# A decoder layer's router fed with residual rows in place of normed rows

## The edit

The transposes read `x_rows` and wait for the residual adds; the order on TensorE is new. The second norm's weights are loaded a second time, as one value for each of 128 partitions and 8 chunks, and VectorE multiplies them into `wr` ahead of its first attention pass. The bias is loaded to all partitions, and the one-row product is gone. VectorE computes each tile's logits as product times inverse root plus bias, the last tile's from another bank. The normed rows are still written and stored for the experts. ScalarE evicts the transposed rows of a tile before it takes that tile's root.

```diff
-        br = sb("br", [1, ROUTES])
+        br, gain2_c = sb("br", [P, ROUTES]), sb("gain2_c", [P, KC])
...
+        def logit_bank(t):
+
+            return (bank[7], bank[2])[t == TILES - 1][:, t * ROUTES:(t + 1) * ROUTES]
...
-            sp.dma_start(br[:, :], b_route).then_inc(small_in, 16)
+            sp.dma_start(br[:, :], b_route[0, :].partition_broadcast(P)).then_inc(small_in, 16)
+            sp.dma_start(gain2_c[:, :], gain2.rearrange("(c p) -> p c", p=P), allow_slow_non_contiguous=True).then_inc(small_in, 16)
             sp.dma_start(wo, w_out.rearrange("p (c n) -> p c n", c=PAIRS)).then_inc(wo_in, 16)
...
-            def turn_h2(t):
-                pe.wait_ge(h2_ready, t + 1)
+            def turn_x1(t):
                 for c in range(KC):
-                    if c % 4 == 0 and t:
-                        pe.wait_ge(h2T_ready, 2 * t - 1 + c // 4)
-                    mm = pe.transpose(S[c // 4][:, (c % 4) * P:(c % 4 + 1) * P], h2_rows[:, t, c * P:(c + 1) * P], ident[:, :])
+                    if c % 4 == 0:
+                        pe.wait_ge(x1_ready, FILLS[-1] + 2 * t + c // 4 + 1)
+                        if t:
+                            pe.wait_ge(h2T_ready, 2 * t - 1 + c // 4)
+                    mm = pe.transpose(S[c // 4][:, (c % 4) * P:(c % 4 + 1) * P], x_rows[:, t, c * P:(c + 1) * P], ident[:, :])
...
             def route(t):
-                o = bank[2][:, t * ROUTES:(t + 1) * ROUTES]
-                pe.matmul(o, ones[0:1, :], br[:, :], start=True, stop=False)
+                o = logit_bank(t)
...
-                    mm = pe.matmul(o, h2T[:, t % 2, c, :], wr[:, c, :], start=False, stop=(c == KC - 1))
+                    mm = pe.matmul(o, h2T[:, t % 2, c, :], wr[:, c, :], start=(c == 0), stop=(c == KC - 1))
...
             mix(first, first + 4)
-            for t in range(TILES):
-                if t + 2 < TILES:
-                    mix(first + 2 * t + 4, first + 2 * t + 6)
-                turn_h2(t)
-                route(t)
+            turn_x1(0)
+            mix(first + 4, first + 6)
+            pe.wait_ge(wr_ready, 1)
+            route(0)
+            turn_x1(1)
+            mix(first + 6, first + 8)
+            route(1)
+            turn_x1(2)
+            turn_x1(3)
+            route(2)
+            route(3)
...
             for t in range(TILES):
                 act.wait_ge(x1_ready, FILLS[-1] + 2 * t + 2)
                 act.activation(h2_rows[:, t, :], x_rows[:, t, :], ACT.Square, accum_out=ss[:, t:t + 1]).then_inc(squares_done, 1)
+                evac_h2T(t)
                 root(var[:, t:t + 1], rs[:, t:t + 1], lambda: act.wait_ge(root_in, 8 + t), root_ready)
-                if t:
-                    evac_h2T(t - 1)
-            evac_h2T(TILES - 1)
...
+            dve.wait_ge(small_in, 64)
+            dve.tensor_tensor(wr[:, :, :], wr[:, :, :], gain2_c[:, :].unsqueeze(2).to_broadcast([P, KC, ROUTES]),
+                              ALU.mult).then_inc(wr_ready, 1)
 
             with dve.Fori(0, SOFT_PAIRS) as n:
...
+            add_mixed(FILLS[-1], FILLS[-1] + 4)
+            for t in range(TILES):
+                norm_rows(t)
+                if t + 2 < TILES:
+                    add_mixed(FILLS[-1] + 2 * t + 4, FILLS[-1] + 2 * t + 6)
...
-            dve.wait_ge(routed, TILES)
             dve.wait_ge(consts_ready, 4)
-            own.mark(dve.tensor_copy(logits[:, :, :], bank[2][:, 0:TILES * ROUTES].rearrange("p (t n) -> p t n", t=TILES)))
...
+            dve.wait_ge(routed, TILES - 1)
+            for t in range(TILES):
+                if t == TILES - 1:
+                    dve.wait_ge(routed, TILES)
+                own.mark(dve.scalar_tensor_tensor(out=logits[:, t, :], in0=logit_bank(t),
+                                                  scalar=rs[:, t:t + 1], in1=br[:, :], op0=ALU.mult, op1=ALU.add))
```

More of the change, by code:

```diff
@@ L241, in decoder_layer @@
         mixed, x1_ready, h2_ready, h2_stored = sem("mixed"), sem("x1_ready"), sem("h2_ready"), sem("h2_stored")
-        turned2, h2T_ready, routed = sem("turned2"), sem("h2T_ready"), sem("routed")
+        turned2, h2T_ready, routed, wr_ready = sem("turned2"), sem("h2T_ready"), sem("routed"), sem("wr_ready")
         gate_in, gate_out = sem("gate_in"), sem("gate_out")
@@ L661, in route @@
                         pe.wait_ge(h2T_ready, 2 * t + 1 + c // 4)
-                    mm = pe.matmul(o, h2T[:, t % 2, c, :], wr[:, c, :], start=False, stop=(c == KC - 1))
+                    mm = pe.matmul(o, h2T[:, t % 2, c, :], wr[:, c, :], start=(c == 0), stop=(c == KC - 1))
                 mm.then_inc(routed, 1)
-            pe.wait_ge(small_in, 48)
             first = FILLS[-1]
             mix(first, first + 4)
-            for t in range(TILES):
-                if t + 2 < TILES:
-                    mix(first + 2 * t + 4, first + 2 * t + 6)
-                turn_h2(t)
-                route(t)
+            turn_x1(0)
[9 more added lines that the diff above has]
+            route(3)
             pe.wait_ge(member_ready, 1)
@@ L853, in _ @@
                 act.wait_ge(wo_in, 16)
-                act.wait_ge(small_in, 48)
+                act.wait_ge(small_in, 64)
                 scale_wo(n)
@@ L1176, in _, with norm_rows @@
             add_mixed(FILLS[4] + 1, FILLS[5])
-            for t in range(TILES):
-                add_mixed(FILLS[-1] + 2 * t, FILLS[-1] + 2 * t + 2)
+            def norm_rows(t):
                 dve.wait_ge(squares_done, TILES + t + 1)
@@ L1196, in best @@
                 own.step(dve.tensor_copy(idx_f[:, lo:lo + TILES, :], top_i[:, lo:lo + TILES, 0:2]))
-            dve.wait_ge(routed, TILES)
             dve.wait_ge(consts_ready, 4)
-            own.mark(dve.tensor_copy(logits[:, :, :], bank[2][:, 0:TILES * ROUTES].rearrange("p (t n) -> p t n", t=TILES)))
-            own.step(dve.tensor_copy(pad[:, 0:TILES, 0:GROUPS],
-                                     bank[2][:, 0:TILES * ROUTES].rearrange("p (t n) -> p t n", t=TILES)[:, :, 0:GROUPS]))
+            dve.wait_ge(routed, TILES - 1)
[4 more added lines that the diff above has]
+                                                  scalar=rs[:, t:t + 1], in1=br[:, :], op0=ALU.mult, op1=ALU.add))
+            own.wait()
+            own.step(dve.tensor_copy(pad[:, 0:TILES, 0:GROUPS], logits[:, :, 0:GROUPS]))
             best(0)
```

## The program it belongs to

```python
x = mixer_sublayer(x, ln1_g[l], w_in[l], mix_norm_g[l], w_out[l])
x = x + hierarchical_moe(rms_norm(x, ln2_g[l]), w_group_router[l], b_group_router[l],
                         w_expert_router[l], b_expert_router[l],
                         w_gate[l], w_up[l], w_down[l])

def rms_norm(x, g):
    y = xf * lax.rsqrt(jnp.mean(xf * xf, axis=-1, keepdims=True) + NORM_EPS)
    return (y * g)

def hierarchical_moe(h, w_gr, b_gr, w_er, b_er, w_gate, w_up, w_down):
    g_prob = jax.nn.softmax(hf @ w_gr + b_gr, axis=-1)
    g_w, g_idx = lax.top_k(g_prob, 1)
    e_logits = jnp.einsum('bsd,gde->bsge', hf, w_er) + b_er
    e_logits = jnp.einsum('bsge,bsg->bse', e_logits, g_onehot)
    e_val, e_idx = lax.top_k(e_logits, MOE_TOPK)
    ...
```

## Baseline

| | |
|---|---|
| median of 3 runs | 565.3 us (563.14 to 565.53) |
| the profiled execution's own time | 565.25 us |
| its span in the profile | 563.5 us |
| TensorE matmuls busy | 486.8 us (86%) |
| VectorE busy | 315.1 us (56%) |
| ScalarE busy | 237.0 us (42%) |
| granted TensorE clock, 320 to 324 us | 1.00 |
| granted TensorE clock, 328 to 349 us | 0.50 |
| main hardware DMA queue, whole span | 11,234 packets, 79.26 MB, 36.8% of 16 engines' span |
| eight transposes of a tile (L652), at full and at half clock | 1.04 us, 1.95 us |
| last pair of residual adds (L1136) | starts 323.43 us, takes 1.40 us |
| output weights: issued at 36.15 us, from issue to landing | 14.0 us |

### Profiler output for the unedited kernel

The page is one execution under the profiler, slowest core; times in us unless marked ns, Lnnn a source line. Parts: engine busy times, 40 slices in busy tenths (PEclk is TensorE's granted clock), DMA queues, the critical chain, the costliest instruction groups (busy, mean ns, idle before and its releaser), DMA issues.

```text
span 563.5 us, 6650 instructions
## 1 busy us (share of the span) xinstructions
PE 486.8 (86%) x2070; PEld 325.7 (58%) x2070; DVE 315.1 (56%) x689; ACT 237.0 (42%) x492; POOL 99.6 (18%) x154
## 2 busy tenths in 40 slices
PE   1699999999999999998999981789999999999400
PEld 1577776777777778563554570556667666666100
DVE  3956556474746431334123637278687787786277
ACT  4435463553546581523100423155464464564132
POOL 2010000000000000000000001306446446355202
PEclk9999999999999996999999965699999999999955
DMA  7259221221212110050022090368879899720173
GB/s 261 97 194 407 92 74 47 92 85 37 74 37 74 38 37 1 0 224 0 1 110 115 19 379 15 115 237 361 347 285 410 316 359 375 304 105 34 38 293 149
DMA packets 16436, 87.88 MB, mean 156 GB/s; under 512 B 4514, under 2 KB 4642, under 8 KB 11682
## 3 DMA queue, kind: packets, MB, share of 16 engines
q1 hardware_dynamic: 11234, 79.26, 36.8%
q0 software_dynamic: 5184, 8.40, 4.3%
HBM read 85.55 MB, written 12.58 MB: 174 GB/s over the span
## 4 chain that ended last, share of the span: by engine, by line
PE 79%; DVE 10%; ACT 3%; DMA 3%; issue 2%; POOLq 0%; SPq 0%; POOL 0%; DVEq 0%; ACTq 0%
PE bank L472 25%; PE bank L741 9%; PE bank L604 7%; PE bank L716 5%; PE bank L721 4%; PE bank L723 4%; PE bank L722 4%; PE bank L497 3%; PE bank L574 3%; PE bank L701 3%; PE bank L508 3%; PE bank L529 2%; DVE x_rows L1329 2%; PE bank L518 2%; PE bank L586 2%
## 5 line engine op out<-in xcount | busy, mean ns | idle before, releaser
L604 PE MATMUL bank<-mixer_w,o_all 128*128 128x512 f32 x128 | 56.5, 596 | 1.8 <-DVE x_rows L1136 1.8
L472 PE MATMUL bank<-hT_high,w_qv_high 128*128 128x512 f32 x128 | 52.8, 412 | 1.7 <-DVE hT_low L1046 1.6
L472 PE MATMUL bank<-hT_low,w_qv_high 128*128 128x512 f32 x128 | 50.5, 395 | 0.0
L472 PE MATMUL bank<-hT_high,w_qv_low 128*128 128x512 f32 x128 | 50.4, 394 | 0.0
L831 ACT ACTIVATE attn<-attn,neg_max 128x128 f32<-128x128 f32 (+3 forms) x48 | 26.6, 558 | 48.7 <-DVE neg_max L1077 48.5
L741 PE MATMUL bank<-set,front 128*128 128x512 f32 x96 | 43.1, 592 | 0.0
L1289 DVE TENSOR_TENSOR gu_low<-set,gu_high 128x1024 fp32r<-128x1024 f32 x36 | 41.8, 1217 | 1.4 <-ACT gu_high L943 1.4
L604 PEld LDWEIGHTS bank<-mixer_w,o_all 128*128 128x128 f32 x128 | 23.9, 190 | 31.4 <-issue 28.4
L1030 DVE TENSOR_TENSOR w_qv_low<-w_raw,w_qv_high 128x1024 fp32r<-128x1024 f32 x16 | 19.6, 1223 | 39.7 <-ACT w_qv_high L787 39.7
L943 ACT ACTIVATE gu_high<-set 128x1024 fp32r<-128x1024 f32 x36 | 35.3, 1047 | 8.5 <-issue 8.5
L721 PE MATMUL bank<-gu_high,xT_high 128*128 128x512 f32 x96 | 38.8, 404 | 0.0
(11 more groups left out here) (207 smaller groups left out, 983.8 us busy)
## 6 DMA issues: line engine op xcount, KB each, us to landing
set<-w_expert SPq DMA_DIRECT2D x12, 2048.0 KB, 10.7
w_raw<-w_qkv SPq DMA_DIRECT2D x24, 512.0 KB, 3.5
set<-w_expert SPq DMA_DIRECT2D x12, 1024.0 KB, 11.2
attn<-w_expert SPq DMA_DIRECT2D x4, 2048.0 KB, 9.8
mixer_w<-w_out SPq DMA_DIRECT2D x1, 4096.0 KB, 14.0
attn<-w_expert SPq DMA_DIRECT2D x4, 1024.0 KB, 6.9
set<-y_dram SPq DMA_DIRECT2D x4, 1024.0 KB, 7.9
x_rows<-x SPq DMA_DIRECT2D x4, 512.0 KB, 6.5
```

Of the source, the lines that this page charges most:

```text
L472: mm = pe.matmul(dst[:, :], w_split[w][of_w][:, c, :], hT[of_h][:, c, :], start=(c + k == 0), stop=(c == KC - 1 and k == 2))
L604: mm = pe.matmul(bank[MIX_BANKS[m]][:, :], o_all[:, n, t * P:(t + 1) * P], wo[:, n, half * 512:(half + 1) * 512], start=(n == lo), stop=(n ...
```

## A guess before measuring

The prediction took TensorE to bound nearly all of the kernel (486.8 of 563.5 us busy). About 3 us gained at the router and about 3 us lost at the start cancel: 565.6 us, range 561.5 to 570.

## Measured

Faster: a run takes 0.76% less time than it did.

| | before | after |
|---|---|---|
| median | 565.4 us (4 runs, 563.14 to 565.53) | 561.07 us (4 runs, 560.26 to 562.49) |
| ratio | | 0.9924, 95% interval 0.9907 to 0.994 |
| profiled execution, its span | 563.5 us | 559.4 us |
| second half of tile 0 added into `x_rows` | 308.12 us | 308.51 us |
| logits read on VectorE | 336.21 us | 330.66 us |

What follows compares the result with a forecast made beforehand.

Steps and rivals of the forecast that it cites:

- the start loses about 3 us: Start: VectorE waits for the gain load (3.8 us of small packets), scores and value weights come late; about 3 us lost.
- The saving at the router: Router: transposes need only the residual adds, so logits come at 332 to 336 instead of 336.2; likeliest 3 us saved.
- The half clock as the reason why TensorE was behind: Router before: TensorE lags at half clock; tile 3's last 16 routing records take 3.60 us, against 1.96 at full clock.
- The gain passes on to the experts: After the router: the likeliest 3 us saved there passes on through ranking and gathers to the experts.
- The strongest other way: Start loses under 1 us, router keeps full clock and saves 4 us, ending at 562; chance of faster 0.34.

## Afterwards

### Why the prediction was wrong

The prediction set a gain of 3 us at the router against a loss of 3 us at the start and came to 565.6 us, in a range from 561.5 (its two terms cancel, which gives 565.3 us; the 0.3 us between decide nothing). Measured were 561.07 us against 565.4. The directions of both terms were right. Both sizes were wrong, and both errors made the forecast too slow.

The main cause of the outcome is that TensorE's routing of the last tile no longer sets when the experts can be chosen. From the second residual add of tile 0 to the first MAX8 (VectorE's choice of the group) the kernel before took 28.45 us and the kernel after 23.06. With the old order and the wait for the normed rows put back, and the bias, the root and the gain left as in the change, it is 27.97 us and 566.2 us in all.

Point by point:

- **The step that failed most: the start loses about 3 us.** The prediction let 64 small packets hold each DMA engine for 3.8 us, at 60 ns each, extrapolated from packets of 2.5 and 7 KB. From that it took two losses: the first scores 4 to 5 us late against 2.7 us of slack on TensorE, and the value weights 3.8 us late against 2.0 us. The load landed 3.3 us after its issue, only 0.1 to 0.3 us more than the small loads beside it, so the packets added at most 0.3 us and not 3.8. The value weights were not late: ScalarE waited 0.76 us for them instead of 1.02. With the gain load moved behind the projection weights it waited 2.94 us, and the first pair was still done at 62.95 us. The first scores did come 4.5 us late (42.75 us against 38.23), but by luck: VectorE waited for the 3 us that any of these small loads takes to land, a term that the sum did not have, and 1.2 us of the 4.5 come from the clock (below). The 3.3 us that are left, against 2.7 us of slack, agree with TensorE's measured wait of 0.52 us.
- **What the start did lose.** The first pair's output was evicted at 64.93 us instead of 63.02. Of these 1.9 us, about 1.2 come from the clock. TensorE's products followed each other every 0.43 us until 29.70 us, before the load was even issued, and every 0.23 us from then on; in the kernel before this changed at 27.20. Those 2.5 us at the slower spacing make 1.2 us, which leaves 0.7 us for the load. The same working gives 0.5 and 0.6 to 0.8 us in the two kernels that keep the early load and put back TensorE's old order, with and without the old waits. The two kernels with added products, which do not have the load and whose spacing changed at 28.0 and 28.9 us, evicted at 63.26 and 63.87 us, as the delay of the clock alone gives within 0.2 us. The medians allow the same: with the load moved behind the projection weights 0.3 us less (560.81 us, within the interval), and 1.1 us between the changed kernel with the old order and waits and the kernel before with only its bias moved, whose stages are equal (27.97 and 27.93 us). So the loss was 0.5 to 0.8 us and not 3.
- **The saving at the router, likeliest 3 us.** It measured 5.39 us in the stage. The prediction let the logits come at 332 to 336, for fear that a half clock would lengthen the last transposes and routings to 14.7 us. The clock held until 330.4. But where it fell at 327.9, in the kernel with the gain load moved behind the projection weights, the stage still took 23.07 us, because less of TensorE's work was left. VectorE's last norm was put near 332 and ended at 330.7. The prediction had left the last pair of residual adds where it was (end near 324.8 us), while TensorE, no longer waiting ahead of the last mix products, let it end at 323.3.
- **The half clock as the reason why TensorE was behind.** This was right for the old order, but it is not all of the gain. With wide products in its gaps the kernel before kept the full clock, took 25.43 us in the stage, 3.0 us less, and 562.88 us in all. About 1.0 us of that stage is the added product itself, so by estimate the half clock cost the old order 4.0 us. The other 1.4 us to 23.06 are the shorter chain: no one-row product at its end, and no norm ahead of the transposes. (At half clock, taking the one-row product away alone brought 0.5 us.) The change removes both costs at once, as it leaves TensorE so little work behind the fall that half the clock costs nothing there.
- **The gain passes on to the experts.** It did, but for 0.9 us: MAX8 came 5.0 us earlier and the end 4.1 us. About 0.4 of that lies between MAX8 and the first gather (14.0 us against 13.6). The rest is not settled; after the first expert's transposes began, that stretch takes 208.7 to 210.5 us in the eight profiles.
- **The strongest other way**, small packets that cost little and a router at full clock, 562 us, is nearly what happened. The prediction had it, and gave it too little weight.

### What to carry to other kernels

When algebra lets a product start before a normalisation, the gain comes from using it, by an earlier start and a new program order; here the algebra with the old order and waits brought nothing (566.2 us), and with the waits gone but TensorE's old order less than 1 us (564.79 against 565.47). Ask which engine ends last after the change: once VectorE's norm set the end, even half the clock on TensorE cost nothing (23.07 against 23.06 us). And price a small odd load by the landing time of the small loads beside it, not by extrapolating from large packets.

### What was not expected of the hardware

- A busy TensorE does not by itself keep its clock. With eight more 128x128 products in the gaps it was never idle from 306 to 336 us, yet the clock fell to 0.50 at 325.0. In the profiled execution with two 512-column products in its gaps the clock stood at 1.00 until about 333, and in the changed kernel, without added products, until 330.4. Each is one execution, so what set the fall is not shown.
- The first rise of the clock, as read from the spacing of the products, moved too, from 27.2 to 29.7 us between profiles whose work up to there is the same. At about 0.47 us for each us of delay, that alone shifts a run by more than a microsecond. The granted clock does not always show it: in the profiles of the kernel before and of the changed kernel it stands at 1.00 from 24 us on, while the products still come 0.43 us apart, at the half clock's spacing.
- A load of 1,024 runs of 4 bytes landed in 3.3 us, 0.1 to 0.3 us more than the small loads beside it.
